# A two-layer decoder trunk on 8 cores: gating weights laid out source-first and loaded later, and block 0's x kept in its rows with the scaled copy in another buffer

## The chip, the cores and the metric

The kernel runs on all 8 cores of one Trainium2 chip. Each core takes one of the 8 sequences of the batch, with the same weights; the cores exchange nothing. The metric is the device time in microseconds of the slowest core.

## The reference

For each sequence x has 2048 positions of 1024 numbers. Two layers are applied, then a last RMSNorm:

```python
for layer in range(DEPTH):
    h = rms_norm(x, norm_w[layer])
    y = chunked_sgu_mixer(h, ...) if layer % 2 == 0 else rglru_mixer(h, ...)
    x = x + y
return rms_norm(x, norm_f_w)
```

Layer A (the first) is the gating layer:

```python
u, v, g = jnp.split(h @ w_in, 3, axis=-1)          # 3 x 2048 columns
u = gelu(u);  v = layer_norm(gelu(v), ln_w, ln_b)
v = v.reshape(B, S // 128, 128, 8, 256)            # chunks of 128 positions, 8 groups
s = einsum('gts,bnsgc->bntgc', w_s * tril, v) + b_s.T[None, None, :, :, None]
y = (u * s.reshape(B, S, 2048) * silu(g)) @ w_out
```

Layer B (the second) projects h to 2 x 1536 columns, runs a causal convolution of width 4 and a gated linear recurrence over the positions, multiplies by silu(gate) and projects back to 1024.

## The kernel before

A core works through four blocks of 512 positions (a block is four row tiles of 128). The program is a list of slots, 40 to a block (SLOTS); each engine runs its own stream over the slots. Block s of layer A takes slots 40 s to 40 s + 39; layer B of block s runs one stage later, woven in between layer A of block s + 1.

In layer A of a block, slots 0 to 15 are the sixteen value units: v_unit(s, k) multiplies row tile k % 4 with value chunk k // 4 (eight matmuls over the 1024 inputs), ScalarE applies gelu and VectorE takes statistics of the result (L1357). Slots 16 to 31 are the sixteen U/G units (L879) with the gating matmuls (L889), slots 32 to 39 the output products (L901), whose results VectorE adds to x (L1485). In blocks 0 and 1 the value chunks lie in four buffers of their own, vw[0] to vw[3]; all other weights of layer A and the output weights of layer B come in chunks of 1 MB (bf16) through four buffers stg. GpSimd's queue issues all these loads (L684, L688, L694), each chunk when TensorE is done with the one four before it. It also computes the roots of the norm (L700), and the first two value chunks are issued before the four roots of block 0, the other two and the first four stg chunks behind them.

SP's queue issues x, the gating weights, the bias row and all writes. Its order is written out by hand in sp_program, with a wait ahead of each step. For block 0: four row tiles of x and the parameters; then, when the first value chunk has landed (d_vw[0]), the gating weights (L609, into ws_raw) and the bias row b_s, broadcast to all partitions (L610). After that, four row tiles of x of block 1 (L580), and x of block 0 once more, this time in quarters of 256 columns (load_quarter, L586), since the scaled copy of x was written over x in its rows (L1087). Quarters 1 to 3 wait until block 1's rows, which lie in the same buffer xa, have been transposed. VectorE adds the output products to the quarters, and SP writes each finished quarter of layer A's result to DRAM (spill, L591). The second layer's norm squares and scales the same tile; scaling writes over it and so waits for all four writes of the block (norm_scale, L1087 with d_sp).

The gating weights come as [group, target, source]; ws_raw has the target on the partitions, in pieces of 128 numbers. GpSimd sets the part above the diagonal to zero (L743), TensorE transposes the eight groups behind value unit 8 (WT_SLOT, L977), VectorE copies them to wcT_f (L1362) and to wcT in bf16 (L1365). Behind unit 10 (RS_SLOT) TensorE multiplies a matrix of ones with wcT_f (the column sums, L985), and VectorE makes of them, with the LayerNorm's bias and b_s, the sixteen tiles of biasT (L1371). The PSUM bank of each unit is handed out in the order of psum_units, seven banks in turn; a unit waits until what was in its bank has been read.

In block 0 ScalarE first computes two small constants of layer B (L1112, L1115), then the four squares of x with their sums (L1073), then the four scalings (L1087).

## Time and profile before

| what | us |
|---|---|
| median of 3 runs | 873.62 (870.09 to 877.39) |
| the profiled execution, its time | 867.4 |
| the profiled execution, its span on core 2, the slowest | 865.7 |
| spans of the cores 0 to 7 | 855.6, 858.2, 865.7, 863.0, 859.2, 864.3, 856.9, 860.6 |
| busy: TensorE, VectorE, ScalarE, GpSimd | 774.5, 577.3, 479.0, 360.7 |

The span goes from the first to the last instruction of the slowest core; all profile rows of this document are of core 2 unless another is named. The time of a run is the slowest core's.

### The profile page before, as it was taken

The page shows a single profiled execution, that of the slowest core. Times are in us where ns is not written, and L with a number is a line of the kernel's source. Part 1 is how long each engine was busy: PE and PEld are TensorE (multiplying, and loading weights), DVE is VectorE, ACT ScalarE, POOL GpSimd, SP SyncE. Part 2 cuts the span into 40 slices and gives each one's busy share as a digit, 9 for nine tenths or more (in the row PEclk, how much of TensorE's full clock was granted, in tenths as well). Part 3 has the DMA queues.
Part 4 walks back from the last instruction along what each step waited for, and adds up shares of the span by engine and source line. Part 5 has one row for each costly group of instructions (what it writes and reads, how often), then busy time and mean ns, then how long its engine had stood idle before and what let it go on. Part 6 is the DMA issues. An engine that isn't in the chain of part 4 may idle for free.

```text
span 865.7 us, 14880 instructions; the slowest of 8 cores (855.6 to 865.7 us)
## 1 busy us (share of the span) xinstructions
PE 774.5 (89%) x4645; PEld 456.5 (53%) x4716; DVE 577.3 (67%) x893; ACT 479.0 (55%) x743; POOL 360.7 (42%) x321
## 2 busy tenths in 40 slices
PE   2799999898999999999998999999998989896882
PEld 2344468543444477656443477466543468762452
DVE  1366562367688784656698775456789775568977
ACT  5223350555767764545865773645766664367852
POOL 4004441104565544113675645103565645025672
PEclk9899999999999999999999999999999999999997
DMA  9997999999696699888879599998979883600004
GB/s 177 176 159 122 203 171 204 185 162 169 107 206 93 98 176 195 171 147 120 120 145 219 89 167 181 171 162 110 152 109 204 138 177 52 96 1 0 1 25 171
DMA packets 103021, 119.79 MB, mean 138 GB/s; under 512 B 2464, under 2 KB 97568, under 8 KB 102944
## 3 DMA queue, kind: packets, MB, share of 16 engines
q0 software_dynamic: 78816, 79.43, 66.0%
q1 hardware_dynamic: 24128, 39.40, 15.1%
q8 instruction: 40, 0.66, 0.3%
q14 instruction: 37, 0.30, 0.1%
HBM read 183.57 MB, written 14.68 MB: 229 GB/s over the span
## 4 chain that ended last, share of the span: by engine, by line
PE 46%; DVE 20%; DMA 10%; issue 10%; ACT 8%; POOL 3%; DVEq 1%; ACTq 0%; POOLq 0%; SPq 0%
PE ps L901 12%; PE ps L868 8%; PE ps L948 7%; PE ps L879 6%; DMA stg<-a_pk 4%; PE ps L918 4%; PE ps L926 4%; DVE XC L1441 4%; DVE THI L1494 4%; DMA vw<-a_pk 3%; DVE GU L1399 3%; PE ps L853 2%; DMA x<-xa 2%; DVE TH L1395 2%; DVE xa L1308 2%
## 5 line engine op out<-in xcount | busy, mean ns | idle before, releaser
L879 PE MATMUL ps<-hTA,stg 128*128 128x512 bf16 x1002 | 232.1, 382 | 10.6 <-DVE TH L1395 7.1
L879 PEld LDWEIGHTS ps<-hTA,stg 128*128 128x128 bf16 x1024 | 98.7, 98 | 127.0 <-issue 18.0
L774 POOL TENSOR_TENSOR vn<-TH,GU 128x512 bf16<-128x512 f32 x64 | 86.4, 1350 | 131.1 <-DVE TH L1406 131.1
L1441 DVE SCALAR_TENSOR_TENSOR XC<-ps,par_sb,XC 128x511 f32<-128x511 f32 x144 | 107.7, 748 | 15.9 <-DVE XC L1433 0.5
L901 PE MATMUL ps<-stg,vn 128*128 128x256 bf16 x1024 | 114.7, 273 | 2.8 <-DMA stg<-a_pk 1.6
L901 PEld LDWEIGHTS ps<-stg,vn 128*128 128x128 bf16 x1024 | 100.0, 98 | 16.2 <-issue 3.5
L918 PE MATMUL ps<-hTB,winB 128*128 128x512 bf16 x365 | 88.3, 381 | 9.4 <-DVE XC L1441 6.5
L926 PE MATMUL ps<-hTB,winB 128*128 128x512 bf16 x376 | 89.4, 385 | 2.3 <-DVE TG L1468 1.7
L684 POOL DMA_DIRECT2D stg<-a_pk x56 | 52.1, 932 | 78.7 <-PE ps L901 31.5
L789 POOL TENSOR_TENSOR AQ<-AT 128x512 f32<-128x512 f32 x42 | 48.4, 1167 | 73.0 <-ACT AT L1108 73.0
L1395 DVE SCALAR_TENSOR_TENSOR TH<-TH,ps 128x512 f32<-128x512 f32 x64 | 43.7, 683 | 46.8 <-ACT TH L1140 46.8
L1129 ACT ACTIVATE vn<-ps 128x512 bf16<-128x512 f32 x64 | 37.1, 593 | 66.0 <-PE ps L868 65.9
L1357 DVE BATCH_NORM_STATS2 stats<-vn 128x6 f32<-128x512 bf16 x64 | 42.7, 687 | 41.9 <-ACT vn L1129 41.7
L1494 DVE TENSOR_TENSOR_SCAN THI<-AT,hstate,THI 128x512 f32<-128x512 f32 x44 | 66.9, 1520 | 3.8 <-POOL THI L757 3.4
L1137 ACT ACTIVATE GU<-ps 128x512 f32<-128x512 f32 x64 | 38.1, 596 | 56.1 <-PE ps L879 31.4
L868 PE MATMUL ps<-vw,hTA 128*128 128x512 bf16 x250 | 59.1, 391 | 8.2 <-DMA vw<-a_pk 7.5
L1073 ACT ACTIVATE junk<-xa 128x1024 bf16<-128x1024 f32 x32 | 33.7, 1054 | 58.1 <-DVE xa L1485 51.8
L948 PE MATMUL ps<-stg,yTB 128*128 128x256 bf16 x576 | 65.5, 273 | 0.0
L918 PEld LDWEIGHTS ps<-hTB,winB 128*128 128x128 bf16 x384 | 36.6, 98 | 48.7 <-issue 11.4
L926 PEld LDWEIGHTS ps<-hTB,winB 128*128 128x128 bf16 x384 | 37.7, 99 | 46.1 <-issue 5.1
L948 PEld LDWEIGHTS ps<-stg,yTB 128*128 128x128 bf16 x576 | 56.4, 98 | 9.7
L720 POOL TENSOR_TENSOR yTB<-THI,TG 128x512 bf16<-128x512 f32 x36 | 48.7, 1366 | 28.7 <-DVE THI L1494 21.3
(126 smaller groups left out, 1179.0 us busy)
## 6 DMA issues: line engine op xcount, KB each, us to landing
stg<-a_pk POOLq DMA_DIRECT2D x56, 1024.0 KB, 13.8
xa<-x SPq DMA_DIRECT2D x40, 512.0 KB, 9.3
stg<-b_out POOLq DMA_DIRECT2D x12, 768.0 KB, 10.6
x<-xa SPq DMA_DIRECT2D x12, 512.0 KB, 10.3
winB<-b_in POOLq DMA_DIRECT2D x4, 1536.0 KB, 37.4
out<-xa SPq DMA_DIRECT2D x12, 512.0 KB, 7.3
vw<-a_pk POOLq DMA_DIRECT2D x4, 1024.0 KB, 23.3
rt<-x SPq DMA_DIRECT2D x4, 512.0 KB, 9.4
```

What stands on the lines that cost most here:

```text
L684: e.dma_start(out=stg[n % 4][:, :].rearrange("p (r n) -> p r n", r=A_ROWS), in_=a_pk_d[p].rearrange("r p n -> p r n")).then_inc(d_stg[n % ...
L720: e.tensor_tensor(out=yB_buf(m), in0=thi_buf(m)[:, :], in1=tg_buf(m)[:, :], op=ALU.mult).then_inc(s_y, 1)
L774: e.tensor_tensor(out=vn[:, :, cc * 128:(cc + 1) * 128], in0=TH[cc % 2][:, :].rearrange("p (j t) -> p j t", j=4), in1=GU[cc % 2][:, :].rea ...
L868: ins = e.matmul(b[:, :], lhsT=hTA[:, dk, j * 128:(j + 1) * 128], rhs=wt[:, dk, :], start=(dk == 0), stop=(dk == 7))
L879: ins = e.matmul(b[:, :], lhsT=wt[:, h, dk, n0:n0 + 128], rhs=hTA[:, dk, :], start=(dk == 0), stop=(dk == 7))
L901: ins = e.matmul(b[:, j2 * 256:(j2 + 1) * 256], lhsT=vn[:, j, cc * 128:(cc + 1) * 128], rhs=wt[:, cc, :], start=(cc == 0), stop=(cc == NCA ...
L918: ins = e.matmul(x_bank(m)[:, :], lhsT=win(c, dk, 0), rhs=hTB[:, dk, :], start=(dk == 0), stop=(dk == 7))
L926: ins = e.matmul(b[:, :], lhsT=win(c, dk, 1), rhs=hTB[:, dk, :], start=(dk == 0), stop=(dk == 7))
L948: ins = e.matmul(b[:, j2 * 256:(j2 + 1) * 256], lhsT=yTB[:, c, j * 128:(j + 1) * 128], rhs=wt[:, c, :], start=(c == 0), stop=(c == NCB - 1))
L1395: e.scalar_tensor_tensor(out=TH[cc % 2][:, :], in0=TH[cc % 2][:, :], scalar=1.0, in1=bank_of[("G", u)][:, :], op0=ALU.add, op1=ALU.mult).t ...
L1441: ins = e.scalar_tensor_tensor(out=xc_buf(m)[:, sh:512], in0=x_bank(m)[:, 0:512 - sh], scalar=par[:, P_CW + t * 12 + c:P_CW + t * 12 + c + 1],
L1494: e.tensor_tensor_scan(out=thi_buf(m)[:, :], data0=at_buf(m)[:, :], data1=thi_buf(m)[:, :], initial=hstate[:, m % NCB:m % NCB + 1], op0=AL ...
```

## The change

Four things are changed.

- The host lays the gating weights out as [source, group, target], so a partition's row is one piece of 4 KB, and the load puts them straight into wcT_f. GpSimd masks them there. The eight transposes, the buffer ws_raw and the two copies go. The column sums move from behind unit 10 to behind unit 8, the bf16 copy and the bias tiles from behind the statistics of unit 11 (the copy: unit 9) to behind those of unit 9.
- SP issues the gating weights and the bias row when the second value chunk has landed (d_vw[1]), not the first.
- Block 0's x stays in its rows: scaling writes to a new buffer xs0, which lies where AQ, THI and TG of layer B are used later. Block 1's x is loaded into xs0 and scaled in place. The residual of block 0 is added in the rows, half of two row tiles at a time, so block 0's four quarter loads go, and its writes read from the rows. The second layer's norm of block 0 reads and scales rows.
- On ScalarE, block 0's scalings are woven in between its squares, and the two constants come behind them; on VectorE, the constants made of these come behind the first norm.

```diff
-WT_SLOT, RS_SLOT = 8, 10
+RS_SLOT = 8
+WS_AFTER = 1
...
-    ws_raw = U.take("ws_raw", [128, 8, 128], F32)
     wcT_f = U.take("wcT_f", [128, 8, 128], F32)
     bs_b = U.take("bs_b", [128, 8, 128], F32)
+    xs0 = Region(at_at + 8192).take("xs0", [128, 4, D], F32)
...
     def scaled(kind, tb, j):
 
         if (kind, tb) == ("B", 3):
             return xs3[:, j, :].rearrange("p (q n) -> p q n", q=4)
-        return rows(kind, j)
+        if (kind, tb) == ("A", 0):
+            return xs0[:, j, :].rearrange("p (q n) -> p q n", q=4)
+        return rows(kind, tb, j)
...
-            e.dma_start(out=xa[:, 1 + j, :], in_=src[r:r + 128, :]).then_inc(d_x[j], 16)
+            to = xs0[:, j, :] if (kind, tb) == ("A", 1) else xa[:, 1 + j, :]
+            e.dma_start(out=to, in_=src[r:r + 128, :]).then_inc(d_x[j], 16)
...
-            e.dma_start(out=quarter(x1_d, s, q),
-                        in_=xa[:, q, :].rearrange("p (j n) -> p j n", j=4)).then_inc(d_sp[q], 16)
+            from_ = xa[:, q, :].rearrange("p (j n) -> p j n", j=4) if s else xa[:, 1:5, q * 256:(q + 1) * 256]
+            e.dma_start(out=quarter(x1_d, s, q), in_=from_).then_inc(d_sp[q], 16)
...
-        w.wait_ge(d_vw[0], 16)
-        e.dma_start(out=ws_raw[:, :, :], in_=a_w_s_d.rearrange("g t s -> t g s")).then_inc(d_ws, 16)
+        w.wait_ge(d_vw[WS_AFTER], 16)
+        e.dma_start(out=wcT_f[:, :, :], in_=a_w_s_d).then_inc(d_ws, 16)
...
-            if s < 2:
+            if s == 1:
                 load_quarter(s, 0)
-            if s == 1:
                 e.dma_start(out=nfw[:, :], in_=nfw_d.partition_broadcast(128)).then_inc(d_nfw, 16)
-            for q in (1, 2, 3):
+            for q in (1, 2, 3) if s else ():
...
-        for j in range(4):
-            norm_sq("A", 0, j)
-        for j in range(4):
-            norm_scale("A", 0, j)
...
+        norm_sq("A", 0, 0)
+        norm_sq("A", 0, 1)
+        norm_scale("A", 0, 0)
+        norm_sq("A", 0, 2)
+        norm_scale("A", 0, 1)
+        norm_sq("A", 0, 3)
+        norm_scale("A", 0, 2)
+        norm_scale("A", 0, 3)
...
-                if s == 0 and k == WT_SLOT + 1:
-                    for half in range(2):
-                        w.wait_ge(s_wsT, half + 1)
-                        e.tensor_copy(out=wcT_f[:, half * 4:(half + 1) * 4, :].rearrange("p g t -> p (g t)"),
-                                      in_=bank_of[("W", half)][:, :]).then_inc(s_wcf, 1)
-                    w.wait_ge(s_wcf, 2)
+                if s == 0 and k == RS_SLOT + 1:
+                    w.wait_ge(s_mask, 1)
                     e.tensor_copy(out=wcT[:, :, :], in_=wcT_f[:, :, :]).then_inc(s_wc, 1)
-                if s == 0 and k == RS_SLOT + 1:
                     w.wait_ge(d_bs, 16)
...
-                w.wait_ge(d_xq[q], 16 * (s + 1))
-                e.tensor_tensor(out=part, in0=part, in1=bank_of[("O", 8 * s + i)][:, :],
+                if s:
+                    w.wait_ge(d_xq[q], 16 * s)
...
-        "a_w_s": np.ascontiguousarray(w["a_w_s"][0]),
+        "a_w_s": np.ascontiguousarray(w["a_w_s"][0].transpose(2, 0, 1)),
```

On SP's queue, from the gating weights of block 0 to the writes of its result, the program before has these rows (d_vw0 is the landing of the first value chunk, s_G counts U/G units, s_T transposes, s_rA residual additions; the DMAs of L586 are block 0's quarters):

```order
L609 DMA ws_raw<-a_w_s 128x8x128 [waits d_vw0]
L610 DMA bs_b<-a_b_s 128x1024
L580 DMA xa<-x 128x1024 [waits s_G,s_T] x4
L586 DMA xa<-x 128x4x256
L586 DMA xa<-x 128x4x256 [waits s_T] x3
L591 DMA x<-xa 128x4x256 [waits s_rA] x4
```

and the changed program these:

```order
L620 DMA wcT_f<-a_w_s 128x1024 [waits d_vw1]
L621 DMA bs_b<-a_b_s 128x1024
L591 DMA xs_104<-x 128x1024 [waits s_G,s_T] x4
L603 DMA x<-xa 128x4x256 [waits s_rA] x4
L591 DMA xa<-x 128x1024 [waits s_T,s_G]
```

The gating weights have moved behind the second value chunk, the four quarter loads are gone, and block 1's x goes to the buffer xs0 (xs_104).

On TensorE, from value unit 8 on (vw_108 is the third value chunk, s_mask the mask of the gating weights, s_wcf their copies, s_vg the gelus that free the banks), the program before has

```order
L868 MATMUL ps<-vw_108,hTA 128x512 [waits d_vw2]
L868 MATMUL ps<-vw_108,hTA 128x512 x7
L977 MATMUL ps<-ident,ws_raw 128x128 [waits s_mask,s_vg]
L977 MATMUL ps<-ident,ws_raw 128x128 x3
L977 MATMUL ps<-ident,ws_raw 128x128 [waits s_vg]
L977 MATMUL ps<-ident,ws_raw 128x128 x3
L868 MATMUL ps<-vw_108,hTA 128x512 [waits s_vg]
L868 MATMUL ps<-vw_108,hTA 128x512 x7
L868 MATMUL ps<-vw_108,hTA 128x512 [waits s_vg]
L868 MATMUL ps<-vw_108,hTA 128x512 x7
L985 MATMUL ps<-wcT_f,ones_m 128x512 [waits s_const,s_wcf,s_vg]
L985 MATMUL ps<-wcT_f,ones_m 128x512 [waits s_wcf,s_vg]
```

and the changed program

```order
L878 MATMUL ps<-vw_108,hTA 128x512 [waits d_vw2]
L878 MATMUL ps<-vw_108,hTA 128x512 x7
L987 MATMUL ps<-wcT_f,ones_m 128x512 [waits s_const,s_mask,s_vg]
L987 MATMUL ps<-wcT_f,ones_m 128x512 [waits s_vg]
...
L878 MATMUL ps<-vw_109,hTA 128x512 [waits d_vw3,s_vg]
L878 MATMUL ps<-vw_109,hTA 128x512 x7
L878 MATMUL ps<-vw_109,hTA 128x512 [waits s_vg]
L878 MATMUL ps<-vw_109,hTA 128x512 x7
L878 MATMUL ps<-vw_109,hTA 128x512 [waits s_bias]
```

The transposes are gone, the column sums stand directly behind unit 8 and wait for the mask, and unit 14, not the first U/G unit, is the first that waits for the bias tiles (s_bias).

## Rows read from the trace of the kernel before

**Rows 1.** The page, chain that ended last, by engine.

```profile
PE 46%; DVE 20%; DMA 10%; issue 10%; ACT 8%; POOL 3%; DVEq 1%; ACTq 0%; POOLq 0%; SPq 0%
```

**Rows 2.** TensorE's waits in 0 to 60, 60 to 130, 130 to 220: total, times, longest.

```profile
PE ps L868 <- DMA vw<-a_pk: 7.5, 2, 6.2
...
PE ps L879 <- DMA stg<-a_pk: 1.6, 2, 1.3
...
PE ps L853 <- ACT xa L1087: 2.4, 1, 2.4
```

**Rows 3.** The chain in order of time, 0 to 190: start, us, what.

```profile
13.69 26.72 DMA vw<-a_pk
...
44.12 0.95 PE ps L977 x8
...
49.12 1.95 PE ps L985 x4
...
59.71 5.83 PE ps L879 x27
...
82.84 22.87 DMA stg<-a_pk
...
154.71 10.37 DMA x<-xa
```

**Rows 4.** Windows: length, busy by engine, granted clock, DMA share, GB/s.

```profile
37.20:44.00 6.80, 3.24 (x8) 1.36 (x10) 4.95 (x9) 0.00 (x0) 1.22 (x3) 0.51 1.16 168
...
166.50:171.00 4.50, 4.22 (x17) 2.57 (x19) 3.07 (x5) 3.34 (x5) 0.00 (x0) 0.62 1.10 146
182.00:186.00 4.00, 3.29 (x16) 1.30 (x14) 2.46 (x4) 1.71 (x3) 0.00 (x0) 1.00 1.17 162
```

**Rows 5.** DMA issues, 15.0 to 15.3, the fourth value chunk: us to landing.

```profile
vw<-a_pk POOLq DMA_DIRECT2D x1, 1024.0 KB, 33.1
```

**Rows 6.** DMA issues: gating weights, bias row, and an x load issued at 74.7.

```profile
ws_raw<-a_w_s SPq DMA_DIRECT2D x1, 512.0 KB, 18.7
bs_b<-a_b_s SPq DMA_DIRECT2D x1, 512.0 KB, 21.1
...
xa<-x SPq DMA_DIRECT2D x1, 512.0 KB, 9.0
```

**Rows 7.** Timeline, issues of GpSimd and SP, 60 to 130: start, us, what.

```profile
71.56 0.98 POOL L684 DMA_DIRECT2D stg<-a_pk  x1
...
74.69 15.02 SPq L580 DMA_DIRECT2D xa<-x  x4
89.75 39.13 SPq L586 DMA_DIRECT2D xa<-x  x4
...
121.90 6.98 SPq L586 DMA_DIRECT2D xa<-x  x3
```

**Rows 8.** Timeline, 13 to 44 us: start, us, what, idle before.

```profile
13.69 1.79 POOL L688 DMA_DIRECT2D vw<-a_pk  x2
...
18.44 0.39 SPq L609 DMA_DIRECT2D ws_raw<-a_w_s  x1
...
23.80 10.52 PE L868 MATMUL ps<-vw,hTA 128*128 128x512 bf16 x47
...
37.25 1.10 POOL L743 TENSOR_SCALAR_AFFINE_SELECT ws_raw<-ws_raw 128x1024 f32<-128x1024 f32 x1 [18.02 <-DMA ws_raw<-a_w_s]
...
38.69 4.84 DVE L1357 BATCH_NORM_STATS2 stats<-vn 128x6 f32<-128x512 bf16 x8
```

**Rows 9.** DMA issues at 121.9 (quarter 1), 154.7 and 341 (last writes, blocks 0, 1).

```profile
xa<-x SPq DMA_DIRECT2D x1, 512.0 KB, 10.8
...
x<-xa SPq DMA_DIRECT2D x1, 512.0 KB, 10.4
...
x<-xa SPq DMA_DIRECT2D x1, 512.0 KB, 7.9
```

**Rows 10.** Core 3, TensorE's waits in 0 to 62 and 62 to 220.

```profile
PE ps L868 <- DMA vw<-a_pk: 3.8, 2, 2.7
...
PE ps L853 <- ACT xa L1087: 4.0, 1, 4.0
```

More of the change, by code:

```diff
@@ L176 @@
 LOAD_AT = by_slot((max(chunk_end_slot(CHUNKS[k]) for k in range(n - 3)), n) for n in range(4, len(CHUNKS)))
-WIN_AT = {34: 0, 44: 1, 51: 2, 54: 3}
+WIN_SLOTS = (34, 44, 51, 54)
+WIN_AT = dict(zip(WIN_SLOTS, range(4)))
 GATES_AT = 32
@@ L196, in units_of_A @@
             out.append(("V", 16 * s + k))
-            if s == 0 and k == WT_SLOT:
-                out += [("W", 0), ("W", 1)]
             if s == 0 and k == RS_SLOT:
@@ L271, in build_program @@
     a_pk_d = din("a_pk", [16, A_ROWS, 128, 4096 // A_ROWS])
-    a_w_s_d = din("a_w_s", [8, 128, 128])
+    a_w_s_d = din("a_w_s", [128, 8, 128])
     a_b_s_d = din("a_b_s", [1024])
@@ L497, in final_group, with in_rows, in_quarters, rows @@
         return tb if tb < 3 else 3 + j
-    def rows(kind, j):
+    def in_rows(j):
+        return xa[:, 1 + j, :].rearrange("p (q n) -> p q n", q=4)
+    def in_quarters(j):
+        return xa[:, 0:4, j * 256:(j + 1) * 256]
+    def rows(kind, tb, j):
         if kind == "B":
-            return xa[:, 0:4, j * 256:(j + 1) * 256]
-        return xa[:, 1 + j, :].rearrange("p (q n) -> p q n", q=4)
+            return in_quarters(j) if tb else in_rows(j)
+        if tb == 1:
+            return xs0[:, j, :].rearrange("p (q n) -> p q n", q=4)
+        return in_rows(j)
     def scaled(kind, tb, j):
@@ L514, in result @@
             return rt[j // 2][:, j % 2, :].rearrange("p (q n) -> p q n", q=4)
-        return rows("B" if tb == 3 else "A", j)
+        return in_quarters(j) if tb == 3 else in_rows(j)
     def result_part(tb, q, jp):
@@ L527, in columns @@
             return xs3[:, j, dk * 128:(dk + 1) * 128]
-        if kind == "B":
+        if kind == "A" and tb < 2:
+            return xs0[:, j, dk * 128:(dk + 1) * 128]
+        if kind == "B" and tb > 0:
             return xa[:, dk // 2, j * 256 + dk % 2 * 128:j * 256 + dk % 2 * 128 + 128]
@@ L742, in pool_program @@
         w.wait_ge(d_ws, 16)
-        e.affine_select(out=ws_raw[:, :, :], in_=ws_raw[:, :, :], pattern=[[0, 8], [-1, 128]],
+        e.affine_select(out=wcT_f[:, :, :], in_=wcT_f[:, :, :], pattern=[[0, 8], [1, 128]],
                         compare_op=ALU.is_ge, fill=0.0, base=0,
-                        channel_multiplier=1).then_inc(s_mask, 1)
+                        channel_multiplier=-1).then_inc(s_mask, 1)
         e.memset(hc[:, :, :], 0.0)
@@ L971, in units_of_A @@
                 v_unit(s, k)
-                if s == 0 and k == WT_SLOT:
+                if s == 0 and k == RS_SLOT:
+                    w.wait_ge(s_const, 3)
                     w.wait_ge(s_mask, 1)
                     for half in range(2):
-                        b = bank(("W", half))
-                        for i in range(4):
-                            ins = e.transpose(out=b[:, i * 128:(i + 1) * 128],
-                                              in_=ws_raw[:, half * 4 + i, :], identity=ident[:, :])
-                        ins.then_inc(s_wsT, 1)
-                if s == 0 and k == RS_SLOT:
-                    w.wait_ge(s_const, 3)
-                    for half in range(2):
-                        w.wait_ge(s_wcf, half + 1)
                         b = bank(("RS", half))
@@ L1072, in norm_sq @@
                 w.wait_ge(junk_by[0], junk_by[1])
-            e.activation(out=junk[:, :].rearrange("p (q n) -> p q n", q=4), in_=rows(kind, j), func=AF.Square,
+            e.activation(out=junk[:, :].rearrange("p (q n) -> p q n", q=4), in_=rows(kind, tb, j), func=AF.Square,
                          accum_out=ss[:, q:q + 1]).then_inc(s_sq, 1)
@@ L1086, in norm_scale @@
                     w.wait_ge(d_sp[t], 16 * (tb + 1))
-            e.activation(out=scaled(kind, tb, j), in_=rows(kind, j), func=AF.Identity,
+            e.activation(out=scaled(kind, tb, j), in_=rows(kind, tb, j), func=AF.Identity,
                          scale=rstd[:, q:q + 1]).then_inc(s_xs, 1)
@@ L1337, in carry @@
                             op=ALU.add).then_inc(s_hca, 1)
+        for j in range(4):
+            norm_ms("A", 0, j, 1)
+        for j in range(4):
+            norm_evac("A", 0, j)
         w.wait_ge(s_k, 2)
@@ L1344, in dve_program @@
                         op0=ALU.mult).then_inc(s_kb, 1)
-        for j in range(4):
-            norm_ms("A", 0, j, 1)
-        for j in range(4):
-            norm_evac("A", 0, j)
         w.wait_ge(s_z, 1)
@@ L1358, in units_of_A @@
                            in_=vn[:, j, nb * 512:(nb + 1) * 512]).then_inc(s_bn, 1)
-                if s == 0 and k == WT_SLOT + 1:
-                    for half in range(2):
-                        w.wait_ge(s_wsT, half + 1)
-                        e.tensor_copy(out=wcT_f[:, half * 4:(half + 1) * 4, :].rearrange("p g t -> p (g t)"),
-                                      in_=bank_of[("W", half)][:, :]).then_inc(s_wcf, 1)
-                    w.wait_ge(s_wcf, 2)
+                if s == 0 and k == RS_SLOT + 1:
+                    w.wait_ge(s_mask, 1)
                     e.tensor_copy(out=wcT[:, :, :], in_=wcT_f[:, :, :]).then_inc(s_wc, 1)
-                if s == 0 and k == RS_SLOT + 1:
                     w.wait_ge(d_bs, 16)
@@ L1481, in outputs_of_A @@
                 q, jp = out_part(s, i)
-                part = xa[:, q, jp * 512:(jp + 1) * 512]
+                if s:
+                    part = xa[:, q, jp * 512:(jp + 1) * 512].rearrange("p (j n) -> p j n", j=2)
+                else:
+                    part = xa[:, 1 + 2 * jp:3 + 2 * jp, q * 256:(q + 1) * 256]
                 w.wait_ge(s_oA, 8 * s + i + 1)
-                w.wait_ge(d_xq[q], 16 * (s + 1))
-                e.tensor_tensor(out=part, in0=part, in1=bank_of[("O", 8 * s + i)][:, :],
+                if s:
+                    w.wait_ge(d_xq[q], 16 * s)
+                e.tensor_tensor(out=part, in0=part,
+                                in1=bank_of[("O", 8 * s + i)][:, :].rearrange("p (j n) -> p j n", j=2),
                                 op=ALU.add).then_inc(s_rA, 1)
```

13 lines of the change are left out of this document (6 added, 7 removed).

## Prediction

> **What bounds the kernel now.** I read the page first: TensorE heads the chain that ended last with 46% [rows 1], so a microsecond is won only where TensorE waits or runs at its lower clock. The waits of TensorE hold 7.5 us for the value weights in the first 60 us, 6.2 in one piece; from 60 to 130 us 1.6 us for a weight chunk; from 130 to 220 us 2.4 us for a scaled tile [rows 2]. The chain in order of time shows the three places. First, the third value chunk is on its way for 26.72 us and lands at 40.41, and the first U/G unit starts at 59.71. Second, a chunk issued at 82.84 lands at 105.7. Third, the last write of block 0's result to DRAM, issued at 154.71, lands at 165.1, and the first scaled tile of the second layer stands behind it [rows 3]. The windows add the clock: 0.51 of full speed in 37.2 to 44.0 us and 0.62 in 166.5 to 171 us, so largely at 1.2 instead of 2.4 GHz, each time after TensorE had stood [rows 4]. The profiled execution took 867.4 us, 1.7 more than its span and 6.2 less than the median of the runs, 873.6; I work out a saving inside it and take it from the median.
>
> **Part 1: the loads of the first 60 us.** The first value chunk has landed at 18.4, when SP, which waits for it, issues the gating weights [rows 8]; the third lands at 40.4, the fourth at about 47.7 (14.6 + 33.1) [rows 3, 5]. Between the third and the fourth, with nothing else moving, lie 7.3 us: that is a chunk's price. From 18.4 to 40.4 two chunks should have taken 14.6 us and took 22.0, so the gating weights and the bias row, 512 KB each and issued from 18.4 on, cost the weight queue 7.4 us. The gating weights are 1024 pieces of 512 B. They landed after 18.7 us, at 37.1; the bias row, 128 pieces of 4 KB behind them on the same queue, came 2.9 us later [rows 6]. After the change the gating weights have the bias row's form. What such a load costs the weight queue I take from 71.6 to 105.7 us: three chunks (21.9 us, and 2 to start) took 34.1 with five 512 KB loads beside them, four of x and block 0's first quarter; (34.1 - 23.9) / 5 = 2.0 us each [rows 3, 7]. So the two loads cost 4.0 instead of 7.4 us, all of it after the second chunk, since SP now issues them at its landing: second chunk 18.4 + 7.3 = 25.7, third 25.7 + 7.3 + 4.0 = 37.0, fourth 44.3, first U/G chunk 51.6.
>
> TensorE is done with the first two chunks at 34.3, as before [rows 8]; it waits 2.7 instead of 6.2 us. For the lower clock after that I charge 1.7 us, what it cost after the shorter of the two stops: 4.5 us at 0.62 [rows 4]. Then come eight units of 1.73 (six, with a gap of 0.17, took 10.52 [rows 8]) and the column sums, 1.95 [rows 3]: 37.0 + 1.7 + 13.8 + 1.95 = 54.5. The transposes of the gating weights, 0.95 us on TensorE [rows 3], and their copies on VectorE are gone and no longer in that sum. Against 59.7 this is 5.2 us. Ends: if the third chunk stays at 40.4, only the transposes and the 0.2 us behind their copies go, 1.2 us; if nothing is left of stop and clock loss, the units end at 50.1 and the first U/G chunk, 51.6, sets the start: 8.1 us.
>
> Moved waits. The column sums now stand behind unit 8, at 40.4, and want the masked gating weights; all of TensorE is queued behind them. Issued at 25.8, with the 9.0 us of an x load of the same form [rows 6], the weights land at 34.8; the mask takes 1.1. VectorE is held by the constants that GpSimd writes behind the mask: its first statistics were at 38.69 [rows 8], and come at about 36.4. It then has ten at 0.61 (4.84 for eight), a copy of 0.7 and sixteen bias rows in some 4.3 us: done at 47.5. Unit 14 now waits for the bias (its bank was the sums') and starts at 54.5 - 3.5 = 51.0, so there are 3.5 us of room. The norm of x: scaling is woven into the squares, so the first scaled tile is ready some 2 us earlier. That serves nothing, since unit 0 waits for the first chunk at 18.4; while the fourth root, and with it the third chunk's issue at 13.69, slips by about 1.3 us. The weight queue then still holds the second chunk, so this costs 0. Exponential and logarithm go behind the scaling, with one or two table loads; ScalarE's first unit is not out before 18.4 + 1.7. Cost 0; were this cover gone, 1 to 3 us of ScalarE, which waits for TensorE anyway.
>
> **Part 2: U and G of block 0.** Every load here is issued on TensorE's own progress, so the shift of part 1 carries. Block 0's first quarter load is gone: 2.0 us of the weight queue ahead of the chunk of 105.7. TensorE waited 1.6 us for chunks there [rows 2]; I take all of it, ends 0 and 1.6. The residual in two half rows has the same 128x512 elements.
>
> **Part 3: the end of block 0.** SP's queue runs as a line. Three quarters and four writes land one after the other, the first at 132.7 (121.9 + 10.8), the last at 165.1 (154.7 + 10.4): seven of them, 5.4 us apart [rows 3, 7, 9], though a write is issued only every 7 us. The three quarters (1.5 MB) go, and the line is empty when each write comes. Alone, the last write of block 1 took 7.9 us [rows 9]. Between it and 10.4 I take 9.1: landing 163.8, 1.3 us less of TensorE's 2.4 us. The rest is a stop like those of 182 to 186 us, through which the clock stayed at 1.00 [rows 4], so the 1.7 us of lower clock go too: 3.0 us. Ends: 0, if the last write takes 10.4 whatever is ahead of it, and 2.4 + 1.7 = 4.1. The second layer's row buffers, SP's later order and the banks (turned by two places, each still used again after seven units) ask nothing new.
>
> The Trainium skill (DMA: Bandwidth & Descriptors, Specifications) puts the smallest transfer at line rate at 512 B. By that, the new layout of the gating weights gives nothing and the sum loses most of part 1. Here 512 B pieces needed 18.7 us where the same bytes in 4 KB pieces added 2.9 [rows 6]. What the rule says would come out as rival A.
>
> **Sum.** 5.2 + 1.6 + 3.0 = 9.8 us on core 2. Cores that waited less gain less: core 3 (863.0 us) waited 3.8 us for value weights, half of core 2's, but 4.0 for the scaled tile [rows 10]. Some 3 us in part 1 and up to 5.7 in part 3 bring it to about 855, core 2 to 865.7 - 9.8 = 855.9: it stays last. After 220 us TensorE waits for VectorE and ScalarE, tied to its own order, so the shift reaches the end. 873.6 - 9.8 = 863.8.
>
> **Rivals.** A: the load time is conserved. The gating weights cost what they did, only later; the third chunk stays at 40.4 and part 1 gives 1.2: 1.2 + 1.6 + 3.0 = 5.8, so 867.8. For it: the third chunk's landing counts all bytes ahead of it, and these are the same. Against: the 2.9 us.
> B: the last write still takes 10.4 us. The quarter issued at 121.9 with nothing ahead of it took 10.8 [rows 9], so an empty line need not help. 5.2 + 1.6 = 6.8: 866.8.
> C: both stops vanish with their clock loss, 8.1 + 1.6 + 4.1 = 13.8: 859.8.
> D, slower: the column sums wait for the gating weights, which are issued 7.4 us later and wanted earlier. If these take 18.7 us again, they land at 44.5 and are masked at 45.6, and TensorE stands from 40.4: sums until 47.6, unit 14 ready at 56.3, VectorE done with the bias at 45.9 + 11.1 = 57.0, U/G at 57.0 + 3.5 = 60.5, with the lower clock 62.5, 2.8 us later than now. With the 1.6 kept and B beside it 874.8. It decides from a landing later than 39.3 us on (masked after 40.4) and makes the whole slower from about 44 us.
>
> **How the numbers follow.** Forecast 0.52, A 0.14, B 0.15, C 0.13, D 0.06. The range has C below and A and B above, with 3 to 4 us for the spread of the runs (870.1 to 877.4): 857.0 to 871.5. What a measurement of this kernel can tell from no change is about 1%, 8.7 us. Faster by more holds most of the forecast (0.40 of 0.52) and C, 0.53; the rest of the forecast, A, B and some of D are within 1%, 0.43; slower 0.04.
>
> **What would show it.** In the profile after: the third value chunk landing near 37, the gating weights masked before 40.4, waits for value weights near 3 us in all, the first U/G unit near 54.5; no wait for a chunk near 100 us; the last write of block 0 in about 9 us, and the clock at 1.00 behind it. Wrong: a wait of the column sums or of unit 14 (D); the third chunk near 40 (A); a write of 10 us (B); a gain that stands at 180 us and is gone at 800.

## The result, and the profile after

The changed kernel took 866.83 us, the median of 7 runs, against 874.41 us for the kernel before on the same chip: a ratio of 0.9929, interval 0.9907 to 0.9952, that is 6.2 us less (4.2 to 8.1). The forecast was 9.8 less. Here and below, medians are over all runs, while ratios and intervals leave out runs in which the cores of a die ran slower (901.04 before, 942.77 after), so a ratio is not the quotient of the two medians, which differ by 7.6 us here. The profiled execution took 867.92 us; core 4 is now the slowest, and the rows are its own unless another core is named.

The page of the changed kernel, its first line, the chain that ended last by engine, and the traffic:

```profile
span 866.4 us, 14920 instructions; the slowest of 8 cores (853.8 to 866.4 us)
...
PE 44%; DVE 20%; DMA 11%; issue 10%; ACT 8%; POOL 4%; DVEq 1%; ACTq 0%; POOLq 0%; SPq 0%
...
HBM read 181.48 MB, written 14.68 MB: 226 GB/s over the span
```

This pair of profiles shows no gain at the end (spans 865.7 and 866.4), although the timed runs do: the profiled execution of before, 867.4 us, was quicker than any of its timed runs (870.09 the lowest). So the end of one span is a poor witness here. I read stages instead, as means of the eight cores; a second execution of before and two more of after are at hand (e6, e5 and e9 below). Of these, e5 and e6 ran on one chip and e9 on another, so the pairs to compare are the first two (before, after) and e6 with e5.

| mean of 8 cores, us | before | before, e6 | after | after, e5 | after, e9 |
|---|---|---|---|---|---|
| third value chunk lands | 38.6 | 40.2 | 37.1 | 37.0 | 36.0 |
| first U/G unit starts | 57.4 | 59.0 | 53.1 | 53.2 | 52.2 |
| first projection matmul of layer B, block 0 | 174.7 | 178.7 | 171.0 | 172.1 | 168.2 |
| TensorE's wait for value weights, 0 to 62 | 4.2 | 4.7 | 5.0 | 4.9 | 4.3 |
| for a U/G chunk, 62 to 112 | 0.9 | 1.5 | 2.1 | 2.4 | 1.6 |
| for the scaled tile ahead of it, 140 to 185 | 3.2 | 3.5 | 2.5 | 2.8 | 2.2 |
| span | 860.4 | 867.0 | 860.1 | 859.2 | 856.0 |

TensorE's waits on core 4 in 0 to 60, 60 to 130 and 130 to 220 us (total, times, longest), against [rows 2]; L863, L878, L889 and L1089 are what L853, L868, L879 and L1087 were:

```profile
PE ps L863 <- ACT xs L1089: 10.4, 1, 10.4
PE ps L878 <- DMA vw<-a_pk: 5.2, 2, 4.8
...
PE ps L889 <- DMA stg<-a_pk: 1.9, 1, 1.9
...
PE ps L863 <- ACT xa L1089: 3.6, 1, 3.6
```

The chain in order of time (start, us, what), against [rows 3]:

```profile
14.29 23.38 DMA vw<-a_pk
...
39.70 1.72 PE ps L987 x4
...
70.54 21.75 DMA stg<-a_pk
...
148.44 11.62 DMA x<-xa
160.14 1.16 ACT xa L1089
```

The third value chunk lands at 37.67 and not at 40.41. The chunk that TensorE now waits for was issued at 70.54, not at 82.84: an earlier one of the stream. And the last write of block 0 still takes 11.62 us on this core.

Windows (length, busy by engine, granted clock, DMA share, GB/s), the third of them against [rows 4]:

```profile
15.00:19.00 4.00, 0.00 (x0) 0.00 (x0) 1.15 (x2) 0.95 (x3) 4.00 (x6) 0.81 1.08 130
19.00:26.00 7.00, 6.93 (x25) 3.81 (x26) 1.39 (x2) 1.88 (x2) 0.83 (x3) 0.62 1.13 145
37.20:44.00 6.80, 6.33 (x26) 2.84 (x26) 5.09 (x10) 1.79 (x3) 0.00 (x0) 1.00 1.17 165
68.00:72.00 4.00, 4.00 (x25) 1.99 (x24) 3.59 (x5) 1.53 (x3) 2.15 (x2) 1.00 1.13 155
72.00:76.00 4.00, 4.00 (x27) 1.98 (x25) 2.15 (x4) 1.41 (x3) 1.83 (x2) 1.00 1.08 229
159.00:163.00 4.00, 1.46 (x7) 1.49 (x8) 0.09 (x1) 2.86 (x4) 0.00 (x0) 0.73 1.11 146
```

The lower clock has moved: gone at 37.2 to 44.0 us (1.00, was 0.51), new at 19 to 26 us (0.62). Two of the same windows of the kernel before, core 2, not shown ahead:

```profile
68.00:72.00 4.00, 4.00 (x23) 1.87 (x21) 2.62 (x5) 0.29 (x1) 1.66 (x2) 1.00 0.18 29
72.00:76.00 4.00, 3.95 (x22) 1.97 (x22) 2.79 (x4) 1.99 (x4) 2.30 (x3) 1.00 0.46 37
```

Here the DMA engines stood nearly empty before (share 0.18 and 0.46); after the change they are full (1.13 and 1.08). Core 2 has one of the two widest gaps; the mean share of the eight cores before was 0.38 and 0.89. The prediction never looked at this gap.

The timeline of the first 60 us (start, us, what, idle before), against [rows 8]:

```profile
10.41 3.90 PE L863 MATMUL ps<-ident,xs 128*128 128x128 f32 x16 [10.41 <-ACT xs L1089]
...
19.07 3.57 PE L878 MATMUL ps<-vw,hTA 128*128 128x512 bf16 x8 [4.75 <-DMA vw<-a_pk]
...
26.70 0.33 SPq L620 DMA_DIRECT2D wcT_f<-a_w_s  x1
...
35.37 1.10 POOL L753 TENSOR_SCALAR_AFFINE_SELECT wcT_f<-wcT_f 128x1024 f32<-128x1024 f32 x1 [15.54 <-DMA wcT_f<-a_w_s]
...
37.81 1.89 PE L878 MATMUL ps<-vw,hTA 128*128 128x512 bf16 x8 [0.47 <-DMA vw<-a_pk]
...
45.14 4.22 DVE L1372 SCALAR_TENSOR_TENSOR biasT<-ps,par_sb,bs_b 128x128 f32<-128x128 f32 x16
```

And the DMA issues with the time to landing, against [rows 6, 9]:

```profile
wcT_f<-a_w_s SPq DMA_DIRECT2D x1, 512.0 KB, 8.5
bs_b<-a_b_s SPq DMA_DIRECT2D x1, 512.0 KB, 11.3
...
x<-xa SPq DMA_DIRECT2D x1, 512.0 KB, 11.6
```

### The profile page after: what moved, and what is told of

The parts are those of the page before. It is cut to its first block, busy times and chain, and to the rows that moved or that the text cites. A ratio compares the mean times of both kernels' runs of the same rounds, so it can differ in the third digit from the quotient of the medians.

```text
span 866.4 us, 14920 instructions; the slowest of 8 cores (853.8 to 866.4 us)
## 1 busy us (share of the span) xinstructions
PE 781.9 (90%) x4708; PEld 458.3 (53%) x4708; DVE 575.5 (66%) x891; ACT 479.0 (55%) x743; POOL 360.0 (42%) x321
## 4 chain that ended last, share of the span: by engine, by line
PE 44%; DVE 20%; DMA 11%; issue 10%; ACT 8%; POOL 4%; DVEq 1%; ACTq 0%; POOLq 0%; SPq 0%
PE ps L911 12%; PE ps L958 7%; PE ps L878 7%; PE ps L928 4%; PE ps L889 4%; PE ps L936 4%; DMA stg<-a_pk 4%; DVE XC L1442 4%; DMA x<-xa 4%; DVE THI L1500 4%; PE ps L863 3%; DMA vw<-a_pk 3%; DVE GU L1400 3%; DVE TH L1396 2%; POOL vn L784 2%
## 5 line engine op out<-in xcount | busy, mean ns | idle before, releaser
L889 PE MATMUL ps<-hTA,stg 128*128 128x512 bf16 x1024 | 232.7, 381 | 10.0 <-DVE TH L1396 7.5
L889 PEld LDWEIGHTS ps<-hTA,stg 128*128 128x128 bf16 x1024 | 98.3, 98 | 126.9 <-issue 17.5
L928 PE MATMUL ps<-hTB,winB 128*128 128x512 bf16 x384 | 91.4, 381 | 8.4 <-DVE XC L1442 6.6
L936 PE MATMUL ps<-hTB,winB 128*128 128x512 bf16 x384 | 90.0, 386 | 1.7 <-DVE TG L1469 1.7
L799 POOL TENSOR_TENSOR AQ<-AT 128x512 f32<-128x512 f32 x42 | 48.4, 1167 | 71.5 <-ACT AT L1110 71.3
L1135 ACT ACTIVATE vn<-ps 128x512 bf16<-128x512 f32 x64 | 37.1, 593 | 60.9 <-PE ps L878 60.8
L1143 ACT ACTIVATE GU<-ps 128x512 f32<-128x512 f32 x64 | 38.1, 596 | 56.5 <-PE ps L889 31.8
L878 PE MATMUL ps<-vw,hTA 128*128 128x512 bf16 x256 | 59.5, 389 | 5.2 <-DMA vw<-a_pk 5.2
L1075 ACT ACTIVATE junk<-xa 128x1024 bf16<-128x1024 f32 x28 | 29.5, 1054 | 58.7 <-DVE xa L1490 51.7
L878 PE MATMUL ps<-stg,hTA 128*128 128x512 bf16 x256 | 61.5, 393 | 0.0
## 6 DMA issues: line engine op xcount, KB each, us to landing
x<-xa SPq DMA_DIRECT2D x12, 512.0 KB, 10.9
```

Of the source, the lines that this page charges most:

```text
L799: e.tensor_tensor(out=aq_buf(m)[:, :], in0=at_buf(m)[:, :], in1=at_buf(m)[:, :], op=ALU.mult).then_inc(s_a2, 1)
L878: ins = e.matmul(b[:, :], lhsT=hTA[:, dk, j * 128:(j + 1) * 128], rhs=wt[:, dk, :], start=(dk == 0), stop=(dk == 7))
L889: ins = e.matmul(b[:, :], lhsT=wt[:, h, dk, n0:n0 + 128], rhs=hTA[:, dk, :], start=(dk == 0), stop=(dk == 7))
L928: ins = e.matmul(x_bank(m)[:, :], lhsT=win(c, dk, 0), rhs=hTB[:, dk, :], start=(dk == 0), stop=(dk == 7))
L936: ins = e.matmul(b[:, :], lhsT=win(c, dk, 1), rhs=hTB[:, dk, :], start=(dk == 0), stop=(dk == 7))
```

## The experiments

Each was timed in five rounds against the kernel before, in three groups (e1 to e4, e5 to e8, e9 to e12), each group on one chip.

| run | what it is | us | ratio to before (95%) |
|---|---|---|---|
| e1_ws_only | before, gating weights changed alone | 867.23 | 0.9985 (0.9965 to 1.0005) |
| e2_x_only | before, block 0's x changed alone | 867.40 | 0.9994 (0.9974 to 1.0014) |
| e3_norm_only | before, new order of the norm alone | 866.40 | 0.9984 (0.9967 to 1.0002) |
| e4_ws_x | the change without the norm order | 861.61 | 0.9941 (0.9921 to 0.9962) |
| e5_change_again | the change | 867.44 | 0.9941 (0.9916 to 0.9966) |
| e6_before_again | before | 871.86 | 0.9992 (0.9968 to 1.0016) |
| e7_small_pieces | the change, gating weights in 512 B pieces | 870.65 | 0.9985 (0.9960 to 1.0009) |
| e8_after_first_chunk | the change, their load behind the first chunk | 867.15 | 0.9927 (0.9901 to 0.9952) |
| e9_change_third | the change | 862.78 | 0.9936 (0.9913 to 0.9958) |
| e10_ws_x_again | as e4 | 860.98 | 0.9939 (0.9915 to 0.9963) |
| e11_x_later | e4, block 1's x issued later | 865.64 | 0.9988 (0.9972 to 1.0003) |
| e12_extra_quarter | e4, with one quarter load of block 0 back | 869.07 | 0.9980 (0.9954 to 1.0006) |

The kernel before had 867.82 us in the first group, 873.93 in the second and 867.13 in the third, so only ratios are compared between groups.

**The change and the kernel before once more.** e5 and e9 are the changed kernel unaltered, e6 is the kernel before.

> The whole change once more, beside the same runs of before as the four above. Theory 2: it stands 1.5 us behind the kernel without the new norm order (first gelu of U at 65.1 against 63.6 us there, by the low clock of unit 0), so ratio 0.995 to 0.996 against 0.994; at the last write of block 1 it loses no more than 1 to 2 us (the 3.6 us lost there in the first profile were this execution's). Rival E (the loss at block 1's last write belongs to the change): the interval from there to the next value units is again 4 to 5 us longer than in before, ratio 0.998 to 1.000.

> The kernel before once more, with a profile. Ratio 1.000. It shows how far one execution's stages vary: theory 2 expects the stage from block 1's last write to the next value units, 18.9 us in the median core of the first profile, to lie between 18.5 and 21 us, and the first U/G unit between 55 and 60 us. Rival E: again 18.9, with all cores within 1 us.

> The whole change, now on one chip with the kernel without the new norm order. Ratio to before 0.993 to 0.995. Theory 2 (the early transposes leave TensorE standing over 4 us before unit 0, which then runs at the lower clock; 1.5 us lost at the first U/G unit): 1 to 2 us behind the next kernel. Rival (the order at the start is without effect by the end): within 0.5 us of it.

0.9941, 0.9936 and the first 0.9929 agree, and before against itself gives 0.9992. The gain is 0.6 to 0.7%. The expectation of e5 (0.995 to 0.996, behind the kernel without the norm order) missed. e5 had rival E beside it: what is won is given back at the last write of block 1. In the first pair that is what happened: in means of eight cores ScalarE's stream was 3.8 us ahead at 314 us, 0.6 at 384 us and 0.3 at its end. e5 against e6, on one chip, was 6.7 ahead at 318 us, 6.5 at 390 us and 7.8 at its end. So the loss belongs to the first pair of executions and not to the change.

**One part at a time.** e1 takes the hunks on the gating weights into the kernel before, e2 those on x and the quarters, e3 only the order of the norm; e4 and e10 are the change without e3's part:

```diff
+        for j in range(4):
+            norm_sq("A", 0, j)
+        for j in range(4):
+            norm_scale("A", 0, j)
-        norm_sq("A", 0, 0)
-        norm_sq("A", 0, 1)
-        norm_scale("A", 0, 0)
...
```

> Only the gating weights' part: source-first layout, issued after the second value chunk, column sums behind unit 8, no transposes; norm order and block 0's quarters as before. Theory 1 (the load queue of the first 60 us was what the change freed): third value chunk near 37, first U/G unit at 51 to 54 in the median core (before 55.4 to 59.5), 4 to 6 us less, ratio 0.994 to 0.995. Rival A (load time is conserved): third chunk near 40, ratio 0.998 to 1.000. Rival E (what is won before 340 us is given back at the last write of block 1, whose landing does not move): gain 4 to 6 us at 230 us and under 2 us at 400 us.

> Only block 0's x kept in its rows: no quarter loads in block 0, the rest as before (ws_raw lies elsewhere). Theory 1: the chunk wait near 100 us goes (up to 1.6 us) and the last write of block 0 takes about 9 instead of 10.4 us: 2 to 4 us less, ratio 0.996. Rival B (an empty line does not help the write): at most 1.6 us, ratio 0.998 to 1.000; the wait of the second layer's first transposes stays at 2.4 to 4 us.

> Only the order of squares, scalings and constants at the start. Theory 1: it gains nothing; TensorE transposes early, then stands over 4 us before unit 0, which then runs at the lower clock, some 2 us lost that the wait for the third chunk swallows: ratio 0.999 to 1.001. Rival F: the loss is not swallowed, first U/G unit 2 us later, ratio 1.002.

> The whole change without the new order of squares and scalings. Theory 1: unit 0 at full clock, so the first U/G unit at 51 to 52 in place of 53; one to two us faster than the whole change where the third chunk is not the bound, ratio 0.990 to 0.993. Rival A' (the third chunk's landing sets the start whatever TensorE does before it): same as the whole change, 0.993. Rival E: the gain at 170 us is 5 to 7 us and at 400 us 1 to 2 us less than at 230 us because of the last write of block 1.

> The whole change without the new norm order, again. Theory 2: ratio 0.991 to 0.993, first gelu of U near 63.6 us, a chunk wait of 1 to 3 us near 90 us that before had at half that size.

None of the three parts alone is clear of no change by the slowest core; their sum is 0.4% and the whole gives 0.6 to 0.7%, which these intervals don't tell apart. The mean of the eight spans, over the runs behind the ratios, is a steadier ruler. Against before on the same chip (in brackets two standard errors):

| mean of 8 spans, us | e1 | e2 | e3 | e4 | e5 | e7 | e8 | e9 | e10 | e11 | e12 |
|---|---|---|---|---|---|---|---|---|---|---|---|
| less than before | 1.2 (0.8) | 0.6 (1.0) | 0.9 (1.0) | 5.6 (0.8) | 5.6 (1.1) | 1.1 (1.0) | 4.9 (1.2) | 4.7 (1.2) | 4.1 (1.3) | 1.4 (1.1) | 2.1 (1.2) |

So the parts do not add up: e1 and e2 give 1.8 us between them, and together, as e4, they give 5.6 on the same chip. The forecasts of 0.994 to 0.995 for e1, 0.996 for e2, 0.990 to 0.993 for e4 and 0.991 to 0.993 for e10 all promised too much. The stages (mean of 8 cores; before is the first execution, on another chip than e1 to e4):

| us | before | e1 | e2 | e3 | e4 | e10 |
|---|---|---|---|---|---|---|
| first U/G unit | 57.4 | 51.8 | 56.5 | 56.1 | 51.5 | 53.2 |
| first projection matmul of B, block 0 | 174.7 | 172.7 | 172.4 | 173.8 | 168.2 | 170.6 |
| wait for value weights | 4.2 | 1.8 | 3.8 | 5.9 | 1.2 | 2.8 |
| wait for a U/G chunk | 0.9 | 2.5 | 0.3 | 1.5 | 1.8 | 1.7 |
| wait for the scaled tile | 3.2 | 3.5 | 2.9 | 3.2 | 2.4 | 2.4 |

e1 is the earliest to start U/G but for e4, 5.6 us before the old kernel, and keeps 2.0 at 175 us: part goes back in the wait for a chunk, 2.5 us instead of 0.9, with the quarters still there. Part goes at the end of the block: its wait for the scaled tile is the longest (3.5), and behind that the granted clock fell on most of its cores. In e4, on the same chip and with the quarters gone, both waits are shorter and the matmul comes 4.5 us earlier than in e1, from a start of U/G that differs by 0.3: the early start carries only where the quarters are gone too. These waits hold 1.8 of that 4.5; the rest is not split up further. e2 removes the quarters and starts nearly when before does: its wait for a chunk falls to 0.3 us. On core 0 of e2 all of TensorE's waits in 62 to 112 us are this one row:

```profile
PE ps L902 <- DVE vn L1402: 0.2, 1, 0.2
```

So without the quarter the wait is shorter, by 0.6 us (1.2 against e6), and the earlier start spends that again. Windows of e1, core 1, which keeps the quarters and starts early:

```profile
68.00:72.00 4.00, 4.00 (x23) 1.94 (x22) 2.89 (x4) 1.46 (x3) 2.36 (x3) 1.00 1.14 196
72.00:76.00 4.00, 4.00 (x24) 1.93 (x22) 2.36 (x4) 1.52 (x3) 2.15 (x2) 1.00 1.14 181
```

The gap is filled there too (1.14 and 1.14), so it is the earlier start that fills it.

e4 and e3 show the norm order. Windows of e4, core 3:

```profile
13.00:19.00 6.00, 4.23 (x18) 3.56 (x19) 2.92 (x5) 4.12 (x4) 5.63 (x7) 1.00 1.07 145
19.00:26.00 7.00, 7.00 (x40) 4.12 (x39) 2.58 (x4) 2.48 (x3) 0.40 (x3) 1.00 1.14 156
```

With the old order TensorE's transposes end when the first chunk lands and the clock is granted in full (1.00) in 19 to 26 us; with the new one they end at 14.31, TensorE stands 4.75 us, and the same seven us hold 25 matmuls instead of 40, at 0.62. Yet e4 and e10 take no less time than the change (0.9941, 0.9939 against 0.9941, 0.9936). Nor is an earlier U/G shown: on the one chip that has both, e10 starts it at 53.2 and e9, with the new order, at 52.2. In both it starts 16.1 to 16.2 us behind the landing of the third chunk (37.1 and 36.0). The expectation of e9, 1 to 2 us behind e10, missed; its rival, no effect by the end, came.

**The size of the pieces.** e7 loads the same bytes to the same place at the same time, but from the old order of the groups, so that each piece is 512 B again:

```diff
-    a_w_s_d = din("a_w_s", [128, 8, 128])
+    a_w_s_d = din("a_w_s", [8, 128, 128])
...
-        e.dma_start(out=wcT_f[:, :, :], in_=a_w_s_d).then_inc(d_ws, 16)
+        e.dma_start(out=wcT_f[:, :, :], in_=a_w_s_d.rearrange("g s t -> s g t")).then_inc(d_ws, 16)
```

> The whole change, but the gating weights lie as [group, source, target], so the same bytes come in 1024 pieces of 512 B. Theory 1 (4 KB pieces are what made the load cheap and early): they land about 18 us after issue in place of 8, near 44 us, the column sums wait, first U/G unit at 58 or later, ratio 1.000 or above. Rival A (piece size makes no difference at 512 B): all as in the whole change, mask at 35 us, first U/G unit at 53 us.

DMA issues of e7 with the time to landing:

```profile
wcT_f<-a_w_s SPq DMA_DIRECT2D x1, 512.0 KB, 17.0
bs_b<-a_b_s SPq DMA_DIRECT2D x1, 512.0 KB, 19.7
```

Its timeline at the column sums, on its slowest core:

```profile
43.63 1.10 POOL L753 TENSOR_SCALAR_AFFINE_SELECT wcT_f<-wcT_f 128x1024 f32<-128x1024 f32 x1 [23.68 <-DMA wcT_f<-a_w_s]
...
44.98 3.75 PE L987 MATMUL ps<-wcT_f,ones_m 128*128 128x512 f32 x4 [6.73 <-POOL wcT_f L753]
```

17.0 us instead of 8.5 for the same 512 KB; TensorE stands 6.7 us for the mask and does the sums at half its pace (3.75 us; 1.88 in the same row of the change). The first U/G unit starts at 60.6 (mean), 7.4 us later than in e5 on the same chip, and the ratio is 0.9985: without the 4 KB pieces the change gains nothing that the ratio shows. But the loss is not in the weight queue. Core 0, the third value chunk with its time to landing, and TensorE over the first three chunks:

```profile
vw<-a_pk POOLq DMA_DIRECT2D x1, 1024.0 KB, 19.8
```

```profile
26.00 12.25 PE L878 MATMUL ps<-vw,hTA 128*128 128x512 bf16 x54
```

The chunk, issued at 14.4, has landed at 34.2, before TensorE wants it, and TensorE goes through to unit 8 without a stop. On every core of e7 it lands at 33.6 to 34.9, in e5 at 35.9 to 38.4. What e7 loses is the wait of the column sums for the mask (4.2 to 7.1 us over the cores) and the lower clock behind it, which is rival D of the prediction (there the weights land at 44.5 and U/G starts at 60.5 to 62.5; on core 0 of e7 43.5 and 61.3): the change has moved the sums forward and the load back, and only the short load time makes that fit.

**The place of the load.** e8 is the change with the load issued behind the first value chunk:

```diff
-WS_AFTER = 1
+WS_AFTER = 0
```

> The whole change, but the gating weights and the bias row are issued when the first value chunk has landed, 8 us earlier. Theory 1 (the two loads cost the weight queue the same wherever they stand ahead of the third chunk): second chunk 2 to 3 us later, third chunk as in the whole change, first U/G unit within 1 us of 53. Rival G (the place was what counted): third chunk and first U/G unit 2 us or more later.

U/G starts at 54.4 (53.2 in e5), the ratio is 0.9927 against 0.9941: the time shows no difference. The expectation had the third chunk as in the change; it lands 1.6 us later. The four kernels of this chip together (means of 8 cores, us; the first value chunk lands at 19.0 to 19.2 in all):

| pieces, issued behind | gating weights land | second chunk | third | fourth | first U/G unit |
|---|---|---|---|---|---|
| 512 B, first chunk (e6, the kernel before) | 35.6 | 27.8 | 40.2 | 46.7 | 59.0 |
| 4 KB, first chunk (e8) | 28.2 | 30.9 | 38.6 | 45.0 | 54.4 |
| 512 B, second chunk (e7) | 42.8 | 26.6 | 34.3 | 45.0 | 60.6 |
| 4 KB, second chunk (e5, the change) | 35.2 | 26.8 | 37.0 | 44.2 | 53.2 |

e8 has 4.6 of the 5.8 us that e5 wins over e6 in the start of U/G, so with 4 KB pieces the place matters little. How much of the 4.6 is the layout by itself is not shown: e8 also has no transposes and the earlier sums, and no run has the new layout alone.

**The chunk wait.** Two runs on e4. e11 issues block 1's four x loads later, which takes 2 MB out of the way of the chunk that is waited for (the first square, which needs the tile, moves from slot 26 to 28, in blocks 2 and 3 as well):

```diff
-NSQ_AT = norm_slots((26, 29, 29, 29), (0, 1, 1, 1), (-4, -3, 0, 0))
+NSQ_AT = norm_slots((28, 29, 29, 29), (0, 1, 1, 1), (-4, -3, 0, 0))
+X_LATER = (7, 8, 9, 10)
...
-                        w.wait_ge(s_G, 16 * s + X_AFTER[j])
+                        w.wait_ge(s_G, 16 * s + (X_AFTER if s else X_LATER)[j])
```

e12 puts the first quarter load of block 0 back, into a part of xa that this block no longer uses, and VectorE's additions to that quarter wait for it though they don't read it:

```diff
-            if s == 1:
+            if s < 2:
                 load_quarter(s, 0)
+            if s == 1:
...
-                    w.wait_ge(d_xq[q], 16 * s)
+                    w.wait_ge(d_xq[q], 16 * s + (16 if q == 0 else 0))
```

> As the kernel above, but block 1's four rows of x are issued behind U/G units 7 to 10 instead of 4 to 8, and the first square of that norm two slots later. Theory 3 (the earlier start has used up the 5 us in which the load engines stood idle at 68 to 76 us, so the sixth U/G chunk, sharing the engines with these x loads, now lands late): the chunk wait near 90 us falls from 1 to 3 us to under 1 us, 1 to 2 us less at the first x tile of the second layer; ratio 0.990 to 0.992. Rival H (the wait only moves to the next chunk, all bytes being conserved): waits for chunks up to 120 us of the same sum, ratio as above.

> As the second kernel of this call, with block 0's first quarter load put back at its old place, behind block 1's rows, into rows of xa that nothing reads. Theory 1's price: 2.0 us more of the weight queue near 85 us; the sixth chunk is already ahead of it, so the chunk waits grow by 0 to 2 us. Rival: no difference within 0.5 us, so that the quarter's removal bought nothing in part 2.

TensorE's wait of e11 on core 0, 62 to 112 us, and in the chain of the same core the chunk that it is for:

```profile
PE ps L887 <- DMA stg<-a_pk: 2.7, 1, 2.7
```

```profile
74.61 23.75 DMA stg<-a_pk
```

In e11 the wait doesn't go, it moves one chunk on, to the one issued at 74.6, which is on its way for 23.75 us; in all 1.5 us (mean) against 1.8 and 1.7 in e4 and e10, so rival H came: a load that is only shifted costs the same a little later. The ratio, forecast at 0.990 to 0.992, is 0.9988, clearly above e10's 0.9939 on the same chip. The stages up to 223 us don't show that loss (from 83 us on, 139.1 us against 138.8 in e10), and e11 also squares two slots later in the later blocks; what cost the time is open. e12's wait is 2.5 us, 0.7 to 0.8 more than e4's and e10's: the sign of the quarter's price is right, its size below the 1.6 taken. Its ratio, 0.9980, lost more than that stage explains (its first projection matmul of layer B comes at 169.8, between e4's 168.2 and e10's 170.6); why is open, and the intervals of e10 and e12 overlap.

## Why the prediction was right, and where it was not

The sum, in means of 8 cores, for the first pair and for e6 with e5: first U/G unit 4.3 and 5.8 us earlier; the chunk wait 1.2 and 0.9 longer; lower clock behind that wait 0.6 and 0.6 more; the wait for the scaled tile 0.7 and 0.7 shorter. That leaves 3.2 and 5.0, and the first projection matmul of layer B came 3.7 and 6.6 earlier; less lower clock behind the scaled tile (0.9 and 1.5, under part 3) is of the size of the rest. The timed runs give 6.2 and 5.2, so pairs of executions agree with them to some 2 us and no better. Direction, place and most of the first term were right, the second term had the wrong sign, and the third, with its clock, gave 1.6 to 2.2 of 3.0. The measured 0.7% lies where the prediction put 0.43, within 1%, and not on the side it favoured.

The time came out where rival B stood, 866.8. That is luck: B kept the 1.6 us of part 2, which came with the other sign, and part 3, which B sets at nothing, gave something. Of rival C, the stops did not vanish.

**Part 1, 5.2 us: the sum was about right, its two halves were not.** On single cores the numbers look close: third chunk forecast at 37.0, measured 37.67 on core 4; gating weights 9.0 us after their issue, measured 8.5; masked at 35.9, measured 36.47; first U/G unit at 54.5 on core 2, measured 52.76 there and 52.5 to 54.5 over all cores. Column sums and unit 14 waited for nothing, so rival D did not come. In means, the third chunk came 1.5 and 3.2 us earlier in the two pairs, where 3.4 was forecast, and from its landing to the first U/G unit TensorE took 2.8 and 2.7 us less, where 1.8 was: the transposes are gone, and so is all of the lower clock there.

The step behind the 3.4 was that 512 B pieces cost the weight queue 7.4 us where 4 KB pieces cost 4.0. In the table above the fourth chunk, behind all four loads, lands 1.7 us earlier with 4 KB pieces at the old place and 0.8 at the new one, and the third even comes earlier with 512 B pieces at the new place (34.3 against 37.0). The price of the small pieces was above all their own late landing, 17.0 us against 8.5, and little in the queue beside them. Rival A, the load time conserved, missed the third chunk, but it holds a little later: the last of the first four stg chunks lands at 70.6 and 71.3 in the first pair, at 72.3 and 72.4 in the second.

What moved in 14 to 62 us, before on core 2 and after on core 4, and SP's queue in it (packets, MB, share of the engines' time):

```profile
DMA packets 7875, 7.82 MB, mean 163 GB/s; under 512 B 137, under 2 KB 7744, under 8 KB 7872
...
q1 hardware_dynamic: 1184, 1.05, 10.6%
```

```profile
DMA packets 6971, 7.82 MB, mean 163 GB/s; under 512 B 134, under 2 KB 6712, under 8 KB 6968
...
q1 hardware_dynamic: 288, 1.05, 6.2%
```

The same bytes moved at the same 163 GB/s in either layout; what differs is which load gets its bytes first. The Trainium skill (DMA: Bandwidth & Descriptors, Specifications) puts the smallest transfer at line rate at 512 B. The two rates agree with that. The Trainium skill (the same page, Queues, rings and completion order) has each engine take turns between queues, a packet at a time. If a piece of 512 B takes a turn as one of 4 KB does, SP's queue needs more turns for the same bytes and leaves the weight queue more; the counts and the early third chunk of e7 fit that, but nothing here counts the turns.

**The step that failed inside part 1: "Cost 0" for the new norm order.** The prediction set 2.7 us of standing before the third chunk and 1.7 us of lower clock after it. Measured: 0.47 us of standing there and no lower clock, but 4.75 us of standing before unit 0 and a granted clock of 0.62 through 19 to 26 us, where unit 0 took 3.57 instead of the 1.89 of unit 8. TensorE was late on its own account, so it reached the third chunk as this landed. The two errors about cancel in the start of U/G. e4, which has neither, starts it at 51.5 on another chip, but e10 starts it at 53.2, 1.0 us later than the change on its own chip (e9), and neither ends earlier: no price of the new order is shown in the time.

**Part 2, 1.6 us: wrong sign, minus 0.9 to 1.2 of wait.** The step that failed is "Every load here is issued on TensorE's own progress, so the shift of part 1 carries." The issues do follow (first later chunk at 65.36, was 71.56), but the landings follow only where the DMA engines are free. They were at 68 to 76 us before, on core 2 a cushion of some 5.4 us (4 x 0.82 + 4 x 0.54); the shift of 6 us used it up. The chunk issued 6.2 us earlier (70.54, was 76.75) landed 4.7 us earlier (92.29; before at 96.95, 20.2 us on its way, in the rows below). In means of 8 cores it was issued 4.3 and 5.8 us earlier in the two pairs and landed 0.1 later (92.2, 92.3) and 1.5 earlier (94.6, 93.1).

```profile
76.75 0.94 POOL L684 DMA_DIRECT2D stg<-a_pk  x1
```

```profile
stg<-a_pk POOLq DMA_DIRECT2D x1, 1024.0 KB, 20.2
```

Behind the longer wait the granted clock over 62 to 112 us was lower on two cores (0.97, 0.93) and on three in e5 (0.97 each), where before and e6 have 1.00 on all. e2 shows that the missing quarter alone takes the wait to 0.3, e1 that the earlier start alone takes it to 2.5, and e11 that reordering the loads doesn't help.

**Part 3, 3.0 us: a term mis-sized, 0.7 of wait and part of the clock.** The last write was to take 9.1 us on an empty line. It took 10.04 on core 2 (10.4 before) and 10.1 to 11.6 elsewhere; in means it fell from 11.2 to 10.5 and, e6 to e5, from 11.5 to 10.8, so the empty line gave 0.7 us where 1.3 was taken. On core 4 the clock still fell (0.73 in 159 to 163 us), but not everywhere: in 150 to 190 us the granted clock is below 1.00 on six of eight cores before and seven in e6, on three after, two in e5 and one in e9. Worked out as the prediction does it, length times missing clock, that is 1.5 and 2.1 us before and 0.6, 0.6 and 0.2 after: some 0.9 to 1.5 us in a pair, where 1.7 was forecast. The evidence for B, the quarter that took 10.8 us with nothing ahead of it [rows 9], should have weighed more than the 7.9 us of block 1's last write, for a reason told in the last section.

That a gain at 175 us reaches the end was half shown. In the first pair it did not: 3.7 us at 175 were 0.3 at the end, which is the prediction's own sign of being wrong, and the loss falls at the last write of block 1. In e6 and e5 it did, and the timed runs agree with that pair. From about 570 us on nothing changes hands: ScalarE's last 263 operations take 289 to 290 us (mean of 8 cores) in every kernel here.

## What to carry to other kernels

Give a small load the layout in which a partition's row is one long piece before you let work move ahead to wait for it: here such a load landed in 8.5 instead of 17.0 us beside a full weight queue, and without that the same change won little or nothing. Look at the landing of the load itself and at the chunks beside it apart: they moved in opposite directions. Time the parts together as well as alone, since two of about 1 us each gave 5.6 in one kernel. When work starts earlier, look in the windows for idle DMA time ahead of the next loads: a shift carries only as far as that gap reaches. And where an engine gets work earlier than what follows can start, count the standing behind it and the granted clock after that as its price.
